# The sample's weight chunks in eight slots instead of four, placed by a table

### What is the reference?

```python
merged = (sigmoid(gate_s) * (ssm_out @ w_branch_ssm)
          + sigmoid(gate_a) * (attn_out @ w_branch_attn))
mix = merged @ w_out
h = layer_norm(ALPHA * x + mix, ln1_g, ln1_b)
q = h @ peer_w_q          # then sub-key scores, top-k, and gathered rows of peer_u and peer_v
```

### What was edited?

The 76 chunks no longer take the ring's slots in turn. A table, `HOME`, names a slot for each of them: slots 0 to 3 are the ring, 4 to 7 the four U row slots. Chunks 0 to 31 go round six slots (the first two U slots, then the ring), from chunk 32 on all eight are used. A load waits until the chunk that last had the slot is multiplied; the first two U slots wait for the first pair of heads to be attended and their k and v stored, the other two for the second pair. The store of the last head's k and v is issued before the first chunk instead of after it, the first pair's stores have a semaphore of their own, and GpSimd waits for the last chunk of each U slot before it gathers rows into it.

```diff
+_R, _U = list(range(RING)), list(range(RING, 2 * RING))
+HOME = (_U[:2] + _R) * 5 + _U[:2]
+HOME += _U[2:] + _R + _U[:2] + _R
+HOME += (_U + _R) * ((A_ALL - A_OUT) // (2 * RING))
+BEFORE = [max((b for b in range(c) if HOME[b] == HOME[c]), default=None) for c in range(A_ALL)]
+TURN = [HOME[:c].count(HOME[c]) + (N_GLU // RING if HOME[c] < RING else 0) + 1 for c in range(A_ALL)]
...
+        csem = wsem + [sem(f"chunks_{k}") for k in range(RING)]
+        chunk_at = [ring[:, k, :] for k in range(RING)] + ub
...
-            for n in range(N_SSM + RING - 1, N_GLU + RING):
+            for n in range(N_SSM + RING - 1, N_GLU):
                 sp.wait_ge(used, n - RING + 1)
                 w(n)
-                for j in range(2, NJ):
+                for j in range(2, NJ - 1):
                     tiles = N_SSM + PER_HEAD * (j + 1) - O_FILL
                     if n == tiles + RING:
                         store_kv(j, tiles)
+            store_kv(NJ - 1, N_X)
+
+            def chunks(lo, hi):
+                for c in range(lo, hi):
+                    k = HOME[c]
+                    if BEFORE[c] is not None:
+                        sp.wait_ge(used, N_GLU + BEFORE[c] + 1)
+                    elif k < RING:
+                        sp.wait_ge(used, N_GLU - RING + k + 1)
+                    elif k < RING + 2:
+                        sp.wait_ge(o_ready, 3)
+                        sp.wait_ge(first_stored, PAIRS * 16)
+                    else:
+                        sp.wait_ge(o_ready, 3 * PAIRS)
+                        sp.wait_ge(stored, (NJ - PAIRS + 1) * 16)
+                    sp.dma_start(chunk_at[k], A["w"][N_GLU + c]).then_inc(csem[k], 16)
...
-            stream(N_GLU + RING, N_GLU + A_BS)
+            chunks(0, A_BS)
...
-            stream(N_GLU + A_BS, N_GLU + A_Q + RING)
+            chunks(A_BS, A_Q + 2 * RING)
             sp.wait_ge(a_h, 1)
...
-            stream(N_GLU + A_Q + RING, N_B)
+            chunks(A_Q + 2 * RING, A_ALL)
...
                 for t in range(first, steps):
-                    k = (N_GLU + n + t) % RING
-                    pe.wait_ge(wsem[k], 16 * ((N_GLU + n + t) // RING + 1))
-                    halves(bank, lhs(t), ring[:, k, :], t == 0).then_inc(used, 1)
+                    k = HOME[n + t]
+                    pe.wait_ge(csem[k], 16 * TURN[n + t])
+                    halves(bank, lhs(t), chunk_at[k], t == 0).then_inc(used, 1)
...
-            pool.wait_ge(stored, (NJ + 1) * 16)
+            pool.wait_ge(first_stored, PAIRS * 16)
+            pool.wait_ge(stored, (NJ - PAIRS + 1) * 16)
+            for k in range(URING):
+                pool.wait_ge(used, N_GLU + LAST_IN[RING + k] + 1)
```

More of the change, by code:

```diff
@@ L113 @@
 assert N_GLU % RING == 0 and A_ALL % RING == 0
+_R, _U = list(range(RING)), list(range(RING, 2 * RING))
+HOME = (_U[:2] + _R) * 5 + _U[:2]
+HOME += _U[2:] + _R + _U[:2] + _R
+HOME += (_U + _R) * ((A_ALL - A_OUT) // (2 * RING))
+assert len(HOME) == A_ALL and HOME[-RING:] == _R
+BEFORE = [max((b for b in range(c) if HOME[b] == HOME[c]), default=None) for c in range(A_ALL)]
+TURN = [HOME[:c].count(HOME[c]) + (N_GLU // RING if HOME[c] < RING else 0) + 1 for c in range(A_ALL)]
+RING_USES = N_GLU // RING + HOME.count(0)
+assert all(HOME.count(k) == HOME.count(0) for k in _R)
+LAST_IN = [max(c for c in range(A_ALL) if HOME[c] == k) for k in range(2 * RING)]
 SLOTS_B = 2 * KT
@@ L379, in layer_kernel @@
         wsem = [sem(f"weights_{k}") for k in range(RING)]
+        csem = wsem + [sem(f"chunks_{k}") for k in range(RING)]
+        chunk_at = [ring[:, k, :] for k in range(RING)] + ub
+        first_stored = sem("first_heads_stored")
         used = sem("tile_multiplied")
@@ L476, in store_kv @@
                 sp.dma_start(O["kv"][:, 2 * NG * j:2 * NG * (j + 1), :],
-                             qkv[:, PER_HEAD * j + NG:PER_HEAD * (j + 1), :]).then_inc(stored, 16)
+                             qkv[:, PER_HEAD * j + NG:PER_HEAD * (j + 1), :]).then_inc(
+                                 first_stored if j < PAIRS else stored, 16)
             for m, (kind, x) in enumerate(SSM_ORDER):
@@ L523, in _ @@
                 sp.dma_start(dst, A[name]).then_inc(a_in, 16)
-            sp.wait_ge(stored, (NJ + 1) * 16)
+            sp.wait_ge(first_stored, PAIRS * 16)
+            sp.wait_ge(stored, (NJ - PAIRS + 1) * 16)
             sp.dma_start(ln1, A["ln1"]).then_inc(ln_in, 16)
@@ L884, in query_chunk @@
             def query_chunk(t):
-                n = N_GLU + A_Q + t
-                b, k = t // QPARTS, n % RING
-                pe.wait_ge(wsem[k], 16 * (n // RING + 1))
+                b, k = t // QPARTS, HOME[A_Q + t]
+                pe.wait_ge(csem[k], 16 * TURN[A_Q + t])
                 for kk in range(2):
@@ L893, in query_chunk @@
                         ins = pe.matmul(ps[c * SAMPLE:(c + 1) * SAMPLE, 6 + b, :], hT_a[:, row, :],
-                                        ring[:, k, at:at + 512], start=(row == 0), stop=True, skip_group_check=True)
+                                        chunk_at[k][:, at:at + 512], start=(row == 0), stop=True, skip_group_check=True)
                 ins.then_inc(used, 1)
@@ L929, in at @@
                     n = 3 * k + t
-                    pe.wait_ge(wsem[n % RING], i * (3 * 16) + 16 * (N_B // RING + n // RING + 1))
+                    pe.wait_ge(wsem[n % RING], i * (3 * 16) + 16 * (RING_USES + n // RING + 1))
                     return slot(n % RING)
@@ L957, in _ @@
                 k = t % RING
-                pe.wait_ge(wsem[k], 16 * ((N_MERGE + t) // RING + 1))
+                pe.wait_ge(wsem[k], 16 * (RING_USES + (N_MERGE - N_B + t) // RING + 1))
                 pe.wait_ge(resid, t + 1)
@@ L1000, in query_tile @@
             def query_tile(k):
-                pe.wait_ge(wsem[k % RING], 16 * ((N_OUT + k) // RING + 1))
+                pe.wait_ge(wsem[k % RING], 16 * (RING_USES + (N_OUT - N_B + k) // RING + 1))
                 pe.wait_ge(qh_ready, k + 1)
@@ L1716, in half_norm @@
                 return ins
-            dve.wait_ge(stored, (NJ + 1) * 16)
+            dve.wait_ge(first_stored, PAIRS * 16)
+            dve.wait_ge(stored, (NJ - PAIRS + 1) * 16)
             TT(pairs, ident[:, 0:SAMPLE], ident[:, SAMPLE:P], ALU.add)
```

### What does the profiler show before the change?

One profiled execution on the slowest core, in us unless ns is written; L12 is line 12 of the kernel. 1 busy time (PEld: TensorE's weight loads), 2 busy tenths in 40 slices (PEclk: granted clock), 3 DMA queues, 4 the chain that ended last, 5 costly groups with the idle time before them and its releaser, 6 DMA issues.

```text
span 2642.3 us, 23894 instructions
## 1 busy us (share of the span) xinstructions
PE 2218.3 (84%) x9004; PEld 1298.7 (49%) x9004; DVE 1536.4 (58%) x2413; ACT 204.3 (8%) x383; POOL 878.1 (33%) x828
## 2 busy tenths in 40 slices
PE   8999999987779999997899777777768777677777
PEld 6666667652228888886783323333223332233322
DVE  7799830100027766667867665566666766655665
ACT  0111110210001000000202000000000000000000
POOL 0111111110003253334336444554434454344542
PEclk9999999999999999998898999999999999999999
DMA  5233367879999999999699999999999999999997
GB/s 211 89 133 117 118 244 269 339 300 419 380 378 420 421 422 421 421 421 421 275 404 355 421 422 422 420 414 420 414 423 411 410 418 421 419 421 418 413 422 326
DMA packets 138234, 952.21 MB, mean 360 GB/s; under 512 B 16417, under 2 KB 19233, under 8 KB 30113
## 3 DMA queue, kind: packets, MB, share of 16 engines
q0 software_dynamic: 101376, 725.66, 66.8%
q1 hardware_dynamic: 36770, 225.40, 21.6%
HBM read 943.10 MB, written 6.85 MB: 360 GB/s over the span
## 4 chain that ended last, share of the span: by engine, by line
DMA 45%; PE 27%; DVE 15%; POOL 7%; issue 6%; ACT 0%; SPq 0%; DVEq 0%; POOLq 0%; ACTq 0%
DMA arena<-in_peer_u,arena 32%; PE ps L568 8%; PE ps L591 7%; DMA arena<-in_peer_v,arena 6%; POOL arena L1464 6%; DMA arena<-in_w 6%; DVE arena L1888 5%; PE ps L653 4%; PE ps L802 2%; PE ps L735 1%; POOL arena L1430 1%; PE ps L611 1%; DMA arena<-in_cache 1%; PE ps L624 1%; DVE arena L1747 1%
## 5 line engine op out<-in xcount | busy, mean ns | idle before, releaser
L1050 PE MATMUL ps<-arena 128*128 128x512 f32 x1952 | 913.4, 618 | 296.9 <-DVE arena L1902 286.1
L1888 DVE CUSTOM_DVE_ANT_0 arena<-arena 128x2048 f32<-128x2048 f32 x256 | 586.4, 2291 | 456.8 <-DMA arena<-in_peer_u,arena 456.5
L1050 PEld LDWEIGHTS ps<-arena 128*128 128x128 f32 x1952 | 369.5, 197 | 840.6 <-issue 840.5
L568 PE MATMUL ps<-arena 128*128 128x256 f32 (+1 forms) x2560 | 572.9, 385 | 7.5 <-DVE arena L1851 4.8
L568 PEld LDWEIGHTS ps<-arena 128*128 128x128 f32 x2560 | 489.0, 192 | 83.4 <-DVE arena L1851 5.2
L1464 POOL DMA_INDIRECT arena<-in_peer_u,arena x256 | 324.0, 1266 | 610.4 <-DVE arena L1888 561.2
L1464 POOL DMA_INDIRECT arena<-in_peer_v,arena x256 | 295.2, 1153 | 104.1 <-issue 71.5
L591 PE MATMUL ps<-arena 128*128 128x320 f32 x768 | 216.3, 437 | 0.0
L1430 POOL DMA_INDIRECT arena<-in_peer_u,arena x64 | 85.4, 1334 | 379.6 <-DVE arena L1774 193.6
L1805 DVE CUSTOM_DVE_ANT_0 arena<-arena 128x2048 f32<-128x2048 f32 x64 | 146.2, 2291 | 75.0 <-DMA arena<-in_peer_u,arena 75.0
L1824 DVE SCALAR_TENSOR_TENSOR arena<-arena 128x2048 f32<-128x2048 f32 x63 | 148.1, 2351 | 56.0 <-DMA arena<-in_peer_v,arena 53.3
(11 more groups left out here) (261 smaller groups left out, 1425.3 us busy)
## 6 DMA issues: line engine op xcount, KB each, us to landing
arena<-in_w SPq DMA_DIRECT2D x188, 1024.0 KB, 8.0
arena<-in_cache POOLq DMA_DIRECT2D x48, 768.0 KB, 8.2
arena<-in_cache POOLq DMA_DIRECT2D x16, 1024.0 KB, 7.8
arena<-in_w SPq DMA_DIRECT2D x16, 768.0 KB, 8.4
arena<-in_peer_u,arena POOLq DMA_INDIRECT x320, 17.2
arena<-in_peer_v,arena POOLq DMA_INDIRECT x320, 18.4
out_kv<-arena SPq DMA_DIRECT2D x4, 960.0 KB, 11.6
arena<-in_xT SPq DMA_DIRECT2D x4, 640.0 KB, 7.7
```

The lines of the kernel that those rows point to most:

```text
L568: ins = pe.matmul(out, lhs(k), rhs(k), start=(k == 0), stop=(k == n - 1))
L1050: ins = pe.matmul(ps[:, b0 + q, :], diag[:, e % DIAGS, :], vb[v][:, q * 512:(q + 1) * 512], start=False, stop=True, skip_group_check=True)
L1888: dve.tensor_tensor_reduce(ub[k], ub[k], htok[n // EXPERTS], 1.0, 0.0, ALU.mult, ALU.add, act_[:, place:place + 1]).then_inc(u_used, 1)
```

### How fast was the old version?

| what | before |
|---|---|
| time, median of 3 runs | 2640.25 us (2639.56 to 2643.42) |
| the profiled execution's own time | 2644.22 us |
| span of the profiled execution | 2642.3 us |
| TensorE busy | 2218.3 us, 84% |
| VectorE busy | 1536.4 us, 58% |
| GpSimd busy | 878.1 us, 33% |
| DMA, mean over the span | 360 GB/s |
| loads of in_w with 1024 KB | 188, median 8.0 us from issue to landing |
| sample products (line 802) | 496 matmuls recorded, 125.4 us busy, 39.4 us idle before them, 38.7 us of it until a load of in_w |

### Faster or slower?

The kernel now needs 0.55% less time.

The kernel took 2625.14 us (median of six runs, 2624.03 to 2633.22) against 2640.18 us before in the same job (2639.13 to 2643.42). The ratio is 0.9945, with a 95% interval of 0.9933 to 0.9957: 14.5 us less, between 11.4 and 17.7 (the medians themselves lie 15.0 us apart). The profiled execution took 2624.62 us.

What follows compares the result with a forecast made beforehand. Transfers were taken to set the pace, with gains only where they stood still because all slots were full. Terms of 5.0, 5.5 and 5 us made 15.5 us off 2640.18, forecasting 2624.5 us, likely between 2618 and 2632.

Steps and rivals of the forecast that it cites:

- Transfers set the pace, 2.49 us for a chunk: Sample's 76 chunks, 580 to 801 us: DMA full at 422 GB/s, each chunk 1.94 us matmuls plus 0.55 us waiting.
- The first term: From 500 us, DMA engines 0.81 busy: two chunks land ahead in the two free first U slots, gaining 5.0 us.
- The rival: Near 493 us, chunks and store delay cache loads, TensorE loses 7 us, no gain, about 2641 us; within 0.2% given 0.05.
- The second term: VectorE's pause after the last branch chunk (699.95 us): output chunks land meanwhile, the last after 39.8 us, not 45.35: 5.5 us.
- The third term: Pause from 745.30 us to the query chunks: transfers run on, merge tiles start 38 us after 757.72, not 43.2: 5 us.
- The whole gain is let through: From 801 us: TensorE has no gap, stage starts when sample's indices are ready; all 15.5 us kept, give or take a few.

### Why was the prediction right?

**The main cause.** The sample's 76 chunks are paced by transfers at 421 to 422 GB/s, and the kernel before left the DMA engines partly idle in three places for want of a free slot, and overloaded them in one. The change fills the idle places and, by storing the last head's k and v before the first chunk instead of after it, takes the load off the fourth: from 490 to 800 us the engines move 387 GB/s instead of 364. The stage behind is paced by the same engines, full at 421 GB/s in both kernels, so what they have moved ahead is time gained: the prompt's variance, the first step behind that stage, starts at 1229.80 us instead of 1246.50. The time fell by 14.5 us (11.4 to 17.7), to 2625.14 us, against a prediction of 15.5 and 2624.5 us. The late part alone (eight slots from chunk 32, the rest as before) gave 9.8 us, the early part alone (six slots for chunks 0 to 31, and the store) 5.8 us; together 15.6, the whole effect within the intervals.

**Transfers set the pace, 2.49 us for a chunk: right.** In the changed kernel the waits of 0.55 us behind each 1.94 us come back as soon as the backlog is eaten, and the last output chunk starts 39.77 us after the last branch chunk; the prediction had 39.8.

**The first term, 5.0 us for two chunks landed ahead: right in itself, but a term was left out.** The last branch chunk came 8.42 us earlier. With four slots and only the store moved it came 4.27 us earlier, and the kernel took 4.5 us less (2.1 to 6.9). The prediction counted the store only as a danger to the cache loads. In fact it had been in their way: behind the store a cache load took 13.10 us from 511.87 us, TensorE waited 1.52 and 2.40 us for another load and this one, and TensorE's granted clock stood at 0.50 in the tile behind them. With the store moved to near 492 us, into a stretch where the DMA engines had been 0.66 busy, that tile ended 5.28 us earlier. The two slots put the last branch chunk 5.1 us ahead of where the store alone put it (690.62 and 695.68 us), 4.2 and 3.2 us in two further traces with the same slots; in the times they are not resolved.

**The rival, chunks and store near 493 us hold up the cache loads and cost 7 us: refuted.** TensorE's waits for the cache between 490 and 575 us went from 5.5 us to 3.3 (2.6 and 4.8 in two further traces with the same slots), although the stretch from 490 to 512 us now moves 367 GB/s instead of 251.

**The second term, 5.5 us at the pause before the output product: right.** From the last branch chunk to the last output chunk it is 39.77 us instead of 45.35, 5.58 us less. With the late part alone it is 39.78 us.

**The third term, 5 us at the pause before the queries: over-sized, 2.7 us.** From the first query chunk to the merge tiles it took 40.3 us, not 38 (before: 43.2), and the first query chunk stood 0.2 us further behind the last output chunk: the last four query chunks waited 0.55 us each for in_w. The step that failed let TensorE set the pace from the query chunks on and counted nothing but chunks in the DMA queue. Four copies of h, 256 KB each, stand in the same queue; before the change they met engines with room (182 GB/s from 755 to 760 us, a share of 0.73) and landed in 4.5 us (median), now they met a full stream and took 12.3, while the engines, fully occupied, moved only 213 GB/s from 750 to 755 us. The copies' line in the DMA view of the kernel before and of the changed one, from 735 to 800 us (KB each, median us from issue to landing):

```profile
arena<-arena SPq DMA_DIRECT2D x4, 256.0 KB, 4.5
```

```profile
arena<-arena SPq DMA_DIRECT2D x4, 256.0 KB, 12.3
```

With the copies issued behind the last query chunk the way from the first query chunk to the merge tiles took 35.9 us. That is also less than the 38 the prediction gave it, whose sum does not close: the terms it names, about 32 us for the chunks and 2 us of transposes, make 34, and the other 4 us have no name. From the end of the last query chunk to the merge tiles both kernels take 4.2 us, transposes and the waits between them; with that in place of the 2 us the sum is 36, as measured without the copies.

**The whole gain is let through: right, but the reason was another.** The prediction argued that TensorE has no gap from the merge tiles on and that the stage starts when the sample's indices are ready. An earlier TensorE is not what counts: with the copies of h issued later the merge tiles started 3.66 us earlier still, and yet the variance came at 1230.02 us instead of 1229.80, and the time was 2625.09 us. The first gather of rows, which waits for the indices, stayed where it was (777.37 and 777.67 us); that would explain this run, but not by itself what ends the stage. What sets the end of the stage is the DMA engines: from 800 us to the variance they moved 421 GB/s at a full share in each of the six traces, and VectorE's products of the rows waited 75.0 us in the kernel before and 77.6 us in the changed one until rows had landed. From 490 us to the variance every trace moves the same 301 MB, so the stage ends earlier by what is moved ahead of 800 us. The copies, issued later, still cost the engines 3.3 us there instead of 4.7. This is read from the traces; no run changed the bytes of that stage. That the gain was handed on whole is shown up to 1230 us: the variance step came 16.70 us earlier. Behind it lie 1392.9 us in the changed kernel's profile and 1395.8 us in the earlier one, and in the six traces between 1389.4 and 1395.8, without order by what was changed; a single profile, or a difference of 3 us between two medians, proves nothing here.

So the forecast came out as close as it did partly by luck, because two misses nearly cancelled: some 3 us too little for the early part, where the store was left out, and 2 us too much for the queries.

Left open: why the early part alone gave 5.8 us in time and 8.9 us at the first gather. The spread of its nine runs (2629.22 to 2638.56) is wider than the difference.

### What carries over to other kernels?

Where a stream of loads is paced by its bytes, more buffers are worth the idle time of the DMA engines at the pauses where all buffers are full, and no more: add up those pauses. Look then at what else is issued in the same microseconds; a store moved to an idle stretch was worth as much as two buffers. And ask what paces the next stage, which need not be its busiest engine: here the same DMA engines, so that a gain counts in the bytes moved ahead, and a transfer that is only put off takes its price with it.

### What did the runs show of the hardware?

While copies within on-chip memory were in the queue beside loads, the DMA engines were fully occupied and moved about half of what they move with loads alone: 213 GB/s at a share of 1.03 in the changed kernel, 241 GB/s at 1.03 where the copies were issued later. The copies' own bytes are in these rates. Here is the packet line of the changed kernel's DMA view from 745 to 760 us:

```profile
DMA packets 773, 4.33 MB, mean 289 GB/s; under 512 B 116, under 2 KB 116, under 8 KB 372
```

The 256 packets between 2 and 8 KB are the rows of the four copies, 4 KB each, 1.05 MB together. Against 422 GB/s the three stretches from 745 to 760 us fell short by (69 + 209 + 121) GB/s x 5 us, about 2.0 MB or 4.7 us, beyond the 2.5 us that the copies' own bytes take at that rate. So the stream of loads lost about 3.0 MB, some 7 us, by 1 MB copied.

The loads themselves ran at 420 to 422 GB/s for stretches of 20 us on end. The Trainium skill's page "DMA: Bandwidth & Descriptors", section "Bandwidth", gives 425 GB/s for a transfer of 16 MB with the neighbouring core idle, and the trace agrees to about 1%. The same section gives each core about 358 GB/s when both cores of the pair stream; the loads of the one core that runs here exceed that, and no run here has a second core stream.

TensorE's granted clock stood at 0.50, the 1.2 GHz level, from 740 to 750 us in the changed kernel, after it had been busy for 0.58 us of the 5 us from 735:

```profile
735.00:740.00 5.00, 0.58 (x2) 0.50 (x2) 3.97 (x16) 0.20 (x1) 0.00 (x0) 0.64 1.02 423
740.00:745.00 5.00, 3.04 (x12) 2.03 (x14) 1.22 (x1) 1.20 (x2) 0.00 (x0) 0.50 1.03 426
```

The nine query chunks from 743.93 took 18.67 us, 2.07 each instead of 1.94. This was so before as well (0.50 from 755 to 760 us), and the change left it as it was: in both kernels TensorE waits there 3.28 and 4.17 us for VectorE's layer norm.
